# RG-LRU slots of a two-layer backbone: the whole x projection in five PSUM banks, the gates in a ring of three

**Profiler page.** The page is one execution under the profiler, slowest core; times in us unless marked ns, Lnnn a source line. Parts: engine busy times, 40 slices in busy tenths (PEclk is TensorE's granted clock), DMA queues, the critical chain, the costliest instruction groups (busy, mean ns, idle before and its releaser), DMA issues.

```text
span 2439.6 us, 33992 instructions; the slowest of 8 cores (2425.6 to 2439.6 us)
## 1 busy us (share of the span) xinstructions
PE 1753.6 (72%) x10496; PEld 927.1 (38%) x10496; DVE 1532.7 (63%) x1812; ACT 1288.0 (53%) x1529; POOL 438.3 (18%) x850
## 2 busy tenths in 40 slices
PE   3768787787768888887876898676776777515563
PEld 1435444454445555455543344222332323202221
DVE  2747446654566655676654465489999999862222
ACT  2735444554455545455552233488898898831110
POOL 1011221122112222111222000013233132330000
PEclk9889888889888998989875799888988878767776
DMA  9121212212221111111112563212131230052222
GB/s 211 42 44 23 41 37 45 53 22 44 37 45 31 24 28 24 24 37 28 23 28 50 127 208 121 26 26 40 21 44 29 41 43 14 13 114 71 96 95 82
DMA packets 117472, 131.18 MB, mean 54 GB/s; under 512 B 95888, under 2 KB 96016, under 8 KB 113194
## 3 DMA queue, kind: packets, MB, share of 16 engines
q0 software_dynamic: 40192, 54.53, 14.2%
q1 hardware_dynamic: 74992, 66.08, 9.3%
q10 hardware_dynamic: 2112, 8.39, 1.0%
HBM read 151.63 MB, written 31.88 MB: 75 GB/s over the span
## 4 chain that ended last, share of the span: by engine, by line
PE 40%; DVE 18%; issue 17%; DMA 10%; ACT 9%; POOL 2%; POOLq 1%; DVEq 1%; ACTq 0%; SPq 0%
PE ps L662 16%; PE ps L575 5%; DMA out<-arena 3%; PE ps L677 3%; PE ps L842 3%; DMA arena<-x 2%; DMA o<-arena 2%; DVE arena L1492 2%; DVE arena L1454 2%; DVE arena L1392 2%; DVE arena L1396 2%; PE ps L854 2%; DVE arena L1379 2%; PE ps L592 2%; PE ps L870 2%
## 5 line engine op out<-in xcount | busy, mean ns | idle before, releaser
L662 PE MATMUL ps<-arena 128*128 128x512 bf16 (+1 forms) x2560 | 556.7, 372 | 63.6 <-ACT arena L1006 56.0
L662 PEld LDWEIGHTS ps<-arena 128*128 128x128 bf16 x2560 | 248.9, 101 | 315.6 <-issue 118.1
L443 POOL TENSOR_SCALAR arena<-arena,small 128x128 bf16<-128x128 f32 x544 | 196.9, 385 | 544.0 <-DVE arena L1343 311.9
L1347 DVE SCALAR_TENSOR_TENSOR arena<-arena,small,ps 128x128 f32<-128x128 f32 x512 | 144.9, 342 | 215.9 <-PE ps L710 197.1
L870 PE MATMUL ps<-arena 128*128 128x512 bf16 (+1 forms) x640 | 165.8, 396 | 97.2 <-ACT arena L1149 72.9
L592 PE MATMUL ps<-arena 128*128 128x512 bf16 x512 | 131.8, 425 | 135.0 <-DMA arena<-o 63.8
L842 PE MATMUL ps<-arena 128*128 128x512 bf16 x512 | 146.8, 457 | 73.5 <-DVE arena L1454 73.5
L1011 ACT ACTIVATE arena<-ps 128x512 f32<-128x512 f32 (+1 forms) x160 | 88.7, 555 | 187.7 <-PE ps L662 187.0
L1149 ACT ACTIVATE arena<-ps,rgvh 128x1024 f32<-128x1024 f32 (+1 forms) x192 | 162.3, 902 | 48.1 <-PE ps L870 47.9
L677 PE MATMUL ps<-arena 128*128 128x256 bf16 x1152 | 170.6, 313 | 20.0 <-DVE arena L1355 20.0
L475 POOL TENSOR_TENSOR arena<-arena 128x2048 f32<-128x2048 f32 x16 | 76.5, 4783 | 443.0 <-DVE arena L1477 443.0
(11 more groups left out here) (168 smaller groups left out, 3514.5 us busy)
## 6 DMA issues: line engine op xcount, KB each, us to landing
arena<-hgw POOLq DMA_DIRECT2D x16, 1024.0 KB, 8.9
arena<-x SPq DMA_DIRECT2D x32, 512.0 KB, 5.1
arena<-adaw POOLq DMA_DIRECT2D x12, 1024.0 KB, 10.1
arena<-x SPq DMA_DIRECT2D x4, 2048.0 KB, 35.8
arena<-rgw POOLq DMA_DIRECT2D x32, 256.0 KB, 6.8
x<-arena SPq DMA_DIRECT2D x16, 512.0 KB, 2.9
out<-arena ACTq DMA_DIRECT2D x16, 512.0 KB
arena<-o SPq DMA_DIRECT2D x18, 448.0 KB, 4.5
```

Of the source, the lines that this page charges most:

```text
L443: e.tensor_scalar(out=Sbf[di][:, n, :], in0=Tst[di][(j - 1) % 4], scalar1=RV[d][:, n:n + 1], scalar2=1.0, op0=ALU.mult, op1=ALU.mult).then ...
L662: mm = e.matmul(pb[k % 2][:, 0:sz], lhsT=wq[:, kc, i * 128:(i + 1) * 128], rhs=hT0[:, kc, s0:s0 + sz], start=(kc == 0), stop=(kc == 7))
L1347: e.scalar_tensor_tensor(out=t, in0=Tst[di][(j - 1) % 4], scalar=RV[d][:, n:n + 1], in1=src, op0=ALU.mult, op1=ALU.add).then_inc(v_T, 1)
```

**Starting point.**

| what | before |
|---|---|
| time, median of 3 | 2444.76 us (2444.58 to 2447.08) |
| the profiled execution: time, and span of its slowest core | 2441.25 us, 2439.6 us |
| granted TensorE clock, mean of the 8 cores (from, to) | 0.840 to 0.846 |
| busy over the span: PE, DVE, ACT, POOL | 72%, 63%, 53%, 18% |
| one RG-LRU slot (start of the forward scan to the next, 1718.32 to 1756.06) | 37.74 us |
| VectorE's idle time before V (L1492) in three slots | 2.0 us |

**Computes.**

```python
xb, g = jnp.split(hh @ w_in, 2, axis=-1)          # hh: 256 context + 2048 latent tokens, 1024 wide; 2048 channels each
xb = conv_centred(xb, conv_w, conv_b)              # 4 taps (-2, -1, 0, +1) along the tokens, context and latents apart
r  = sigmoid(xh @ w_a[d] + b_a[d])                 # by heads of 256 channels, d = forward, backward
ig = sigmoid(xh @ w_x[d] + b_x[d])
log_a = -8 * r * softplus(-lam[d])
a, u = exp(log_a), sqrt(-expm1(2 * log_a)) * (ig * xb)
h[t] = a[t] * h[t-1] + u[t]                        # forward and backward, latents start from the context's last state
y = ((h_fwd + h_bwd) * silu(g)) @ w_out
```

**Patch.** The x projection of a slot, context and latents, goes into five neighbouring PSUM banks (`XL` is 2304 wide). The copy of the context into SBUF (`xrc`) is gone: the centre tap is one instruction, and all taps read PSUM. The two units of two banks become three single banks, so the g projection comes in 4 pieces of 512 columns (before: 2 of 1024) and each gate in 5 pieces (before: 3). In the first slot the g projection runs before the second x projection, and the third x projection after the forward gates.

```diff
-UNITS = [(0, 1024), (1024, 1024), (2048, 256)]
+GUNITS = TBS[:4]
...
-        XL = ps_all[:, 0:2048]
-        PU = [ps_all[:, 2048:3072], ps_all[:, 3072:4096]]
+        XL = ps_all[:, 0:2304]
+        PU = [pb[5], pb[6], pb[7]]
...
         def pe_unit_free(e, u):
-            if u >= 2:
-                e.wait_ge(r_ev, u - 1)
+            if u >= 3:
+                e.wait_ge(r_ev, u - 2)
 
         def pe_x(e, c):
-            u = ctx_unit(c)
             e.wait_ge(ld_wx[c % 2], 16 * (c // 2 + 1))
-            pe_unit_free(e, u)
-            for kc in range(8):
-                mm = e.matmul(PU[u % 2][:, 0:256], lhsT=wx[c % 2][:, kc, :], rhs=hT1[:, kc, 0:256], start=(kc == 0), stop=(kc == 7))
-            mm.then_inc(r_un, 1)
             if c > 0:
                 e.wait_ge(r_cl, c)
-            for b in range(4):
+                e.wait_ge(r_cc, c)
+            for s0, sz in TBS:
                 for kc in range(8):
-                    mm = e.matmul(XL[:, b * 512:(b + 1) * 512], lhsT=wx[c % 2][:, kc, :], rhs=hT1[:, kc, 256 + b * 512:768 + b * 512],
+                    mm = e.matmul(XL[:, s0:s0 + sz], lhsT=wx[c % 2][:, kc, :], rhs=hT1[:, kc, s0:s0 + sz],
                                   start=(kc == 0), stop=(kc == 7))
             mm.then_inc(r_xl, 1)
...
         def pe_gates(e, c, d):
...
-                for p, (s0, sz) in enumerate(UNITS):
-                    u = slot_unit(c) + 2 + 6 * d + 3 * axi + p
+                for p, (s0, sz) in enumerate(TBS):
+                    u = slot_unit(c) + 4 + 10 * d + 5 * axi + p
                     pe_unit_free(e, u)
-                    for b0 in range(0, sz, 512):
-                        n = min(512, sz - b0)
-                        for ic in range(2):
...
+                    for ic in range(2):
+                        mm = e.matmul(PU[u % 3][:, 0:sz], lhsT=axb[hh % 2][:, (axi * 2 + d) * 2 + ic, ao * 128:(ao + 1) * 128],
+                                      rhs=xcb[hh % 2][:, ic, s0:s0 + sz], start=(ic == 0), stop=(ic == 1))
                     mm.then_inc(r_un, 1)
 
         def pe_rg(e):
-            for c in range(3):
-                pe_x(e, c)
+            pe_x(e, 0)
+            pe_g(e, 0)
+            pe_x(e, 1)
             for c in range(NCT):
-                pe_g(e, c)
+                if c > 0:
+                    pe_g(e, c)
                 pe_gates(e, c, 0)
+                if c == 0:
+                    pe_x(e, 2)
                 pe_gates(e, c, 1)
                 if c + 3 < NCT:
                     pe_x(e, c + 3)
...
         def act_center(e, c):
...
-            e.copy(out=xrc[c % 2], in_=PU[u % 2][:, 0:256]).then_inc(r_xr, 1)
             if c >= 3:
                 e.wait_ge(r_w, 2 * (c - 3) + 2)
-            e.activation(out=xc[:, 0:256], in_=PU[u % 2][:, 0:256], func=AF.Identity, scale=cw2, bias=cb).then_inc(r_ev, 1)
-            e.wait_ge(r_xl, c + 1)
-            e.activation(out=xc[:, 256:NT], in_=XL, func=AF.Identity, scale=cw2, bias=cb).then_inc(r_ct, 1)
+            e.activation(out=RX[c % 3], in_=XL, func=AF.Identity, scale=cw2, bias=cb).then_inc(r_ct, 1)
...
         def act_rg(e):
             act_center(e, 0)
+            act_g(e, 0)
             act_center(e, 1)
             act_cast(e, 0)
             act_cast(e, 1)
-            act_center(e, 2)
             for c in range(NCT):
...
+                if c > 0:
+                    act_g(e, c)
                 act_gates(e, c, 0)
+                if c == 0:
+                    act_center(e, 2)
                 act_gates(e, c, 1)
...
         def conv_taps(e, c):
...
-                mm = e.scalar_tensor_tensor(out=xc[:, lo:256 + hi], in0=xrc[c % 2][:, lo + sh:256 + hi + sh], scalar=cw, in1=xc[:, lo:256 + hi],
+                mm = e.scalar_tensor_tensor(out=xc[:, lo:256 + hi], in0=XL[:, lo + sh:256 + hi + sh], scalar=cw, in1=xc[:, lo:256 + hi],
                                             op0=ALU.mult, op1=ALU.add)
```

More of the change, by code:

```diff
@@ L197, in build_nc @@
         RO = [A.bf16(2048)]
-        xrc = [A.f32(256) for _ in range(2)]
         assert A.off <= h1_off
@@ L246, in build_nc @@
         r_tl, r_tc, r_cl, r_cc, r_w, r_v, r_h0, r_h = [sem("r_" + n) for n in ("tl", "tc", "cl", "cc", "w", "v", "h0", "h")]
-        r_xb, r_u, r_sum, r_gt, r_xr, r_ct = [sem("r_" + n) for n in ("xb", "u", "sum", "gt", "xr", "ct")]
+        r_xb, r_u, r_sum, r_gt, r_ct = [sem("r_" + n) for n in ("xb", "u", "sum", "gt", "ct")]
         def barrier(e, k):
@@ L338, in sp_out1 @@
             e.wait_ge(r_xb, NCT)
-            e.wait_ge(r_un, slot_unit(NCT - 1) + 14)
+            e.wait_ge(r_un, slot_unit(NCT))
             for i in range(16):
@@ L400, in load_wo1 @@
         def load_wo1(e):
-            e.wait_ge(r_un, slot_unit(NCT - 1) + 2)
+            e.wait_ge(r_un, slot_unit(NCT - 1) + 4)
             for half in range(2):
@@ L478, in pool_gate @@
             e.wait_ge(r_sum, c + 1)
-            e.wait_ge(r_ev, slot_unit(c) + 2)
+            e.wait_ge(r_ev, slot_unit(c) + 4)
             e.tensor_tensor(out=RO[c % 3], in0=RO[c % 3], in1=RG[(2 * c + 1) % 4][:, 256:NT], op=ALU.mult).then_inc(r_gt, 1)
@@ L498, in pool_rg @@
                     if c >= 1:
-                        e.wait_ge(r_un, slot_unit(c - 1) + 2)
+                        e.wait_ge(r_un, slot_unit(c - 1) + 4)
                     load_wg(e, c + 1)
@@ L503, in pool_rg @@
                     if hh >= 2:
-                        e.wait_ge(r_un, slot_unit(c - 1) + 14)
+                        e.wait_ge(r_un, slot_unit(c))
                     e.dma_start(out=axb[hh % 2], in_=rgax_d[hh]).then_inc(ld_ax[hh % 2], 16)
@@ L595, in pe_out1 @@
         def pe_out1(e):
-            e.wait_ge(r_ev, slot_unit(NCT - 1) + 14)
+            e.wait_ge(r_ev, slot_unit(NCT))
             e.wait_ge(r_cl, NCT)
+            e.wait_ge(r_cc, NCT)
             e.wait_ge(ld_wo1, 32)
@@ L821, in slot_unit @@
         def slot_unit(c):
-            return 3 + 15 * c - max(0, c - (NCT - 3))
-        def ctx_unit(c):
-            return c if c < 3 else slot_unit(c - 3) + 14
+            return 24 * c
         def pe_unit_free(e, u):
-            if u >= 2:
-                e.wait_ge(r_ev, u - 1)
+            if u >= 3:
+                e.wait_ge(r_ev, u - 2)
         def pe_x(e, c):
-            u = ctx_unit(c)
             e.wait_ge(ld_wx[c % 2], 16 * (c // 2 + 1))
-            pe_unit_free(e, u)
-            for kc in range(8):
-                mm = e.matmul(PU[u % 2][:, 0:256], lhsT=wx[c % 2][:, kc, :], rhs=hT1[:, kc, 0:256], start=(kc == 0), stop=(kc == 7))
-            mm.then_inc(r_un, 1)
             if c > 0:
                 e.wait_ge(r_cl, c)
-            for b in range(4):
+                e.wait_ge(r_cc, c)
+            for s0, sz in TBS:
                 for kc in range(8):
-                    mm = e.matmul(XL[:, b * 512:(b + 1) * 512], lhsT=wx[c % 2][:, kc, :], rhs=hT1[:, kc, 256 + b * 512:768 + b * 512],
+                    mm = e.matmul(XL[:, s0:s0 + sz], lhsT=wx[c % 2][:, kc, :], rhs=hT1[:, kc, s0:s0 + sz],
                                   start=(kc == 0), stop=(kc == 7))
@@ L847, in pe_g @@
             e.wait_ge(ld_wg[c % 2], 16 * (c // 2 + 1))
-            for p in range(2):
+            for p, (s0, sz) in enumerate(GUNITS):
                 u = slot_unit(c) + p
                 pe_unit_free(e, u)
[L851 to L855, removed]
+                for kc in range(8):
+                    mm = e.matmul(PU[u % 3], lhsT=wg[c % 2][:, kc, :], rhs=hT1[:, kc, 256 + s0:256 + s0 + sz],
+                                  start=(kc == 0), stop=(kc == 7))
                 mm.then_inc(r_un, 1)
@@ L863, in pe_gates @@
             for axi in range(2):
-                for p, (s0, sz) in enumerate(UNITS):
-                    u = slot_unit(c) + 2 + 6 * d + 3 * axi + p
+                for p, (s0, sz) in enumerate(TBS):
+                    u = slot_unit(c) + 4 + 10 * d + 5 * axi + p
                     pe_unit_free(e, u)
-                    for b0 in range(0, sz, 512):
-                        n = min(512, sz - b0)
-                        for ic in range(2):
-                            mm = e.matmul(PU[u % 2][:, b0:b0 + n], lhsT=axb[hh % 2][:, (axi * 2 + d) * 2 + ic, ao * 128:(ao + 1) * 128],
-                                          rhs=xcb[hh % 2][:, ic, s0 + b0:s0 + b0 + n], start=(ic == 0), stop=(ic == 1))
+                    for ic in range(2):
+                        mm = e.matmul(PU[u % 3][:, 0:sz], lhsT=axb[hh % 2][:, (axi * 2 + d) * 2 + ic, ao * 128:(ao + 1) * 128],
+                                      rhs=xcb[hh % 2][:, ic, s0:s0 + sz], start=(ic == 0), stop=(ic == 1))
                     mm.then_inc(r_un, 1)
         def pe_rg(e):
-            for c in range(3):
-                pe_x(e, c)
+            pe_x(e, 0)
+            pe_g(e, 0)
+            pe_x(e, 1)
             for c in range(NCT):
-                pe_g(e, c)
+                if c > 0:
+                    pe_g(e, c)
                 pe_gates(e, c, 0)
+                if c == 0:
```

(38 more changed lines are left out.)

**After the run.** Faster: a run takes 1.2% less time than it did.

The changed kernel takes 2414.51 us (median of 4 runs, 2413.77 to 2418.69) beside 2444.76 us for the kernel before in the same series: a ratio of 0.9877, 95% interval 0.9858 to 0.9896. The forecast was 2407 us with a range of 2394 to 2425. The experiments are judged by a stretch of thirteen slots in each trace as well.

What follows compares the result with a forecast made beforehand. VectorE and a two-slot loop through all engines were taken as equally tight. The loop's 2.7 us a slot gives 35 us over thirteen slots, plus 3 us at the start: 2407 us, range 2394 to 2425.

Steps and rivals of the forecast that it cites:

- 3.9 less for the taps: Taps on VectorE in an RG-LRU slot: with the context read in PSUM, from 11.9 us to about 8.0.
- 1 more for the first W product: VectorE after the shorter taps: the first W product meets about the last 1 us of GpSimd's work, plus 1 us.
- the credit of 2.6 us for ScalarE's waits: ScalarE's idle time before gate and SiLU pieces: three single banks let TensorE run ahead, saving 2.0 plus 0.6 us a slot.
- a loop through all engines: RG-LRU layer, from taps through projections, SiLU, gates and scans to taps again: returns after two slots, as tight as VectorE.
- the loop's halving: The loop returns after two slots, so its saving of 5.4 us in two slots counts as 2.7 a slot.
- the forecast 2.7: Gain a slot from the loop: minus 3.9, plus 1.1, minus 2.6, or minus 5.4 us in two slots.
- the term for the x projection: x projection in the loop, 8.86 us for 32 matmuls: takes the context in behind the taps, plus 1.1 us.
- the reordered first tiles: Start of the layer: hides a g projection but repays part at the third x projection, credited 3 us.
- The way to a longer time: TensorE held at its lower clock: x and g matmuls 29 instead of 17 us, about 2487 us; slower had chance 0.04.

**Why the prediction was right, and what in it was mis-sized.**

**The main cause: the context taps no longer wait for GpSimd.** In the kernel before, the small taps that read only SBUF took 2.79 and 2.13 us while GpSimd's addition and product ran, and 0.47 us otherwise. Each of the two ended 0.3 us after the GpSimd instruction beside it (1733.39 against 1733.10 us, 1737.70 against 1737.42), as a wait would. Read from PSUM they take 0.47 us throughout, the taps of a slot 7.9 instead of 11.9 us. VectorE's busy time over thirteen slots fell from 480.3 to 441.7 us, or 2.97 us a slot; the prediction said 3.9 less for the taps and 1 more for the first W product, which is 2.9, and the two W products did go from 5.01 to 6.03 us. The thirteen slots between the first forward scan and the fourteenth took 493.6 us before and 471.5 us after, 22.1 us less. With the context alone put back into SBUF, they took 486.2 us: 14.7 of the 22.1 us. The Trainium skill states this as a rule: in "SBUF — State Buffer", under "Who interferes with whom", a VectorE instruction with two SBUF inputs contends with a GpSimd instruction that reads SBUF, and one with at most one SBUF input does not, outside the modes that take both ports. The trace agrees on both sides: 2.79 us with two SBUF inputs and 0.47 us with one, each beside a GpSimd addition of 4.5 us.

**The finer ring: a smaller part, and only up to VectorE.** Put alone into the kernel before, as four single banks, it took the thirteen slots from 493.6 to 483.8 us, with VectorE busy for 99% of them. Relieving VectorE alone, by leaving out the context's outer taps, gave 476.8 us. Neither alone reaches the 471.5 us of the change. What three single banks give by themselves was not run.

**The term that was mis-sized: the credit of 2.6 us for ScalarE's waits.** The prediction took a loop through all engines that closes after two slots, so that half of what the loop saves falls to a slot, and let three single banks save 2.0 us a slot before gate pieces and 0.6 before SiLU pieces. Over three slots the waits before gate pieces fell by even more, from 9.8 to 1.8 us (2.7 a slot). But the narrower pieces cost ScalarE 35.9 instead of 31.8 us (1.4 a slot), and the waits before SiLU rose from 2.7 to 4.6 us (0.6 a slot the other way). What is left of 2.6 us is 0.7. By the loop's halving, a slot gains 0.95 us less than the forecast 2.7, or 1.75; measured are 22.1 us over thirteen slots, 1.70 a slot. That they come so close is partly luck: the term for the x projection was too large as well (below), and with it put right the sum gives 2.0. The halving is not confirmed either: with the context's outer taps left out of the kernel before, it asked for 2.4 us a slot (half of 4.9), and 1.3 came. The sum had no term for the narrow pieces, and it overlooked that g now comes in four pieces through three banks: the fourth has to wait until SiLU frees one, and SiLU stood behind Sqrt, a cast and the centre tap on ScalarE. With the first SiLU piece moved ahead of the centre tap the thirteen slots took 461.2 us, 10.3 of the 12.9 us that were missing there, and the kernel 2403.10 us: this wait is most of what was missing.

**The longer x projection.** Forecast was 1.1 us more, because the context comes behind the taps; 40 matmuls took 9.24 us in the slot shown and 9.99 us in the next, against 8.86 us for 32. But the 32 took 8.43 to 10.02 us: over the last twelve x projections the mean went from 9.3 to 9.8 us. The term was 0.5 us, half of the forecast.

**The start.** Forecast were 3 us for the reordered first tiles. With the old order put back alone the kernel took 2418.98 instead of 2414.51 us, but that is the slowest core. On the median core the new order brings the first forward scan 4.6 us forward and the thirteen slots give 4.8 us back (472.4 instead of 467.6 us), so that the layer up to the end takes 898.8 instead of 899.4 us. The credit is not confirmed.

**The way to a longer time.** It was feared that TensorE, with fewer pauses, would be held at its lower clock for whole projections. It was not: the cores' mean granted clock lay between 0.840 and 0.846 before and between 0.844 and 0.854 after. The fourth g piece did run at the lower level in the first slots (3.23 instead of 1.89 us, last section).

**Why the time was still in the range.** The forecast gain was 38 us, 35 in thirteen slots and 3 at the start; measured are 30.3 us between the medians. In the two profiled executions (27.1 us apart in span) the thirteen slots give 22.1 us, the first forward scan comes 5.3 us earlier after the first x projection, the rest of the kernel behind the fourteenth scan is 2.8 us shorter, and the first x projection begins 3.1 us later. The thirteen slots thus fell 13 us short, and the range, which allowed gains from 20 to 51 us, was wide enough for it: the cause and the direction were foreseen, the size was not.

**What to carry to other kernels.**

Before splitting buffers, look for small instructions of VectorE that take several times their usual time beside GpSimd: an input moved from SBUF to PSUM can be worth more than a finer ring. And when a ring is made of fewer or smaller banks, count the pieces of every user against the banks: a user with one piece more than there are banks brings in a wait on whatever the draining engine has ahead of it in its list, as the fourth g piece did here (10.3 us over thirteen slots). Narrower pieces also have a price of their own on the draining engine (here 1.4 us a slot), to be put into the sum. And when a reordered start is tried, compare all cores and the slots behind it, because an early lead can be lost again.

**What the runs showed of the hardware that was not expected.**

In the changed kernel three of the early slots took 37.6 to 37.8 us and gained next to nothing. The fourth g piece shows where the time went; the timeline of one of them, and the busy time and clock of that piece there and in two later slots (the clock is the column after the busy times):

```profile
1637.47 3.23 PE L845 MATMUL ps<-arena 128*128 128x512 bf16 x8 [2.75 <-ACT arena L1148]
...
1640.80 0.60 ACT L1148 ACTIVATE arena<-ps 128x512 bf16<-128x512 f32 x1 [2.49 <-PE ps L845]
```

```profile
1637.45:1640.75 3.30, 3.28 (x9) 1.20 (x10) 3.30 (x2) 0.85 (x2) 0.00 (x0) 0.58 0.02 5
...
1712.80:1714.70 1.90, 1.89 (x9) 0.88 (x10) 1.90 (x1) 0.84 (x2) 0.00 (x0) 1.00 0.00 0
1748.80:1750.70 1.90, 1.86 (x9) 0.91 (x10) 1.90 (x1) 0.87 (x2) 0.00 (x0) 1.00 0.00 0
```

After a pause of 2.75 us the eight matmuls ran at a mean granted clock of 0.58, mostly the lower level of 1.2 GHz, took 3.23 us, and ScalarE waited 2.49 us for them; later, after pauses of 2.91 and 1.29 us, they ran at 1.00 (2.4 GHz) and took 1.89 us. The length of the pause alone does not decide it, and what does is not shown. So the wait for a bank was paid twice in these slots: once as the pause, and once more in the lower clock of the piece behind it. In the kernel with the first SiLU piece moved ahead, the first slots took 34.8, 36.1 and 35.5 us from the start, and every fourth piece in them took 1.89 us. With the first tiles put back into the old order, seven of eight cores left the slow slots after the first one, and the slowest core kept them for four.

Gate pieces of 512 columns took 0.69 us each when ScalarE waited before each of them, and ten pieces (eight of 512, two of 256) took 5.46 us in a row; one of 1024 took 1.11 us.

```profile
1715.29 5.46 ACT L1135 ACTIVATE arena<-ps,rgvh 128x512 f32<-128x512 f32 x10
...
1726.39 0.69 ACT L1135 ACTIVATE arena<-ps,rgvh 128x512 f32<-128x512 f32 x1 [0.19 <-PE ps L859]
```

The Trainium skill, "ScalarE: Activation LUTs", "What ACT_TABLE_LOAD costs", gives about 280 ns and 0.833 ns a column for an activation whose bias is a 128x1 operand, as here, and an overlap of about 93 ns back to back. As an estimate by that, 512 columns would take 0.71 us and 1024 columns 1.13 us, which comes near the 0.69 and 1.11 us here; the overlap shows too, since eight pieces of 0.69 us alone would make 5.52 us.
